# A two-block transformer kernel on one core: TensorE's loops written out, the forget attention's third weight split halved, shared far score tiles, and the last sums through TensorE

### What is the reference?

```python
def first_block(x, ...):
    xn = rms(x); fq, fk, fv, f_logit, nq, kc, ..., gates = split(xn @ w_in)
    o_a = fox_attention(rms(fq), rms(fk), fv, log_sigmoid(f_logit + bias))  # 8 heads of 128
    #   s = q k^T * scale + c[q] - c[k], causal;  p = softmax(s);  o = p v
    o_b = nsa_attention(...)                                                # 8 heads, 3 branches
    x = x + (sigmoid(gate_a) * (o_a @ w_up_fox) + sigmoid(gate_b) * (o_b @ w_up_nsa)) @ w_out
    return x + (silu(rms(x) @ w_gate) * (rms(x) @ w_up)) @ w_down           # hidden 5632

def second_block(x, ...):
    h = concat(meta_tokens (16), x)                                         # 272 tokens
    h = h + rmsnorm(attention_mixer(rmsnorm(h)))                            # 8 kv heads
    h = h + rmsnorm(gla_mixer(rmsnorm(h)))                                  # 4 heads, 2 directions
    return h[16:]

def gla_chunked(q, k, v, g):       # chunks of 64; decays exp(cumsum of g), g <= 0
    # score of query t and key s: sum_d q[t,d] * k[s,d] * exp(b[t,d] - b[s,d])
```

### Which lines change?

1. **TensorE's program has no loops.** All of its `with pe.Fori(a, b)` become Python's `for i in range(a, b)`. The other engines keep theirs. TensorE's waits then compare with constants, and the registers, their arithmetic and the branches are gone. Its listed program grows from 8494 rows to 15181.
2. **Forget attention.** In the loop ACT does the first half of the third split before the exponentials and the second half after them; DVE does the first half between mask and weights. On ACT, in the loop's body, before:

Eight matmuls stand behind the norm's last one. The diff, cut to its core:

```diff
-        def split_hi(act, U, n, i, size=HB * P, tails=None):
+        def split_hi(act, U, n, i, size=HB * P, tails=None, halves=(0, 1)):
-            for h in range(2):
+            for h in halves:
...
+        Y_PE, Y_DVE, Y_STORE = (0, 1, 2, 4), (3, 5, 6, 7), (0, 1, 3, 2, 4, 5, 6, 7)
...
-        lkr = [[(0, (n + 1) * GLA_C) for n in range(GC)], [(n * GLA_C, T) for n in range(GC)]]
+        lkr = [[(0, GLA_C), (0, P), (0, P + GLA_C), (P, T)], [(0, P), (GLA_C, T), (P, T), (P + GLA_C, T)]]
+        lqf = [lk[:, 0, GC - 1, :, 0:P], lk[:, 1, 0, :, P:T]]
+        lke = [[(0, GLA_C), (0, P), (0, P + GLA_C), (0, T)], [(0, T), (GLA_C, T), (P, T), (P + GLA_C, T)]]
...
             for t in range(2):
-                for n in range(GC):
-                    own = n // 2 == t
-                    pair(psS[t][:, n * GLA_C:(n + 1) * GLA_C], 0 if n // 2 >= t else 1, n, t)
-                    if own:
-                        pair(psS[t][:, T + (n % 2) * GLA_C:T + (n % 2 + 1) * GLA_C], 1, n, t)
+                for n in (2 * t, 2 * t + 1):
+                    pair(psS[t][:, n * GLA_C:(n + 1) * GLA_C], 0, n, t)
+                    pair(psS[t][:, T + (n % 2) * GLA_C:T + (n % 2 + 1) * GLA_C], 1, n, t)
+                for c in range(2):
+                    pe.matmul(psS[t][:, (1 - t) * P:(2 - t) * P], lk[:, t, 2 - t, c, t * P:(t + 1) * P],
+                              lqf[t][:, c, :], start=c == 0, stop=c == 1)
...
-            with pe.Fori(1, GLA_H) as h:
+            for h in range(1, GLA_H):
                 gla(h)
...
+            for m, b in zip(Y_PE, y_banks):
+                pe.matmul(b, ident, X[:, 2 * m:2 * m + 2, 0:T], start=True, stop=False)
+            for m, b in zip(Y_PE, y_banks):
+                pe.wait_ge(y_prod, m + 1)
+                pe.matmul(b, ident, y[:, 2 * m:2 * m + 2, 0:T], start=False, stop=True).then_inc(y_pe, 1)
...
+            for n, (m, b) in enumerate(zip(Y_PE, y_banks)):
+                act.wait_ge(y_pe, n + 1)
+                act.activation(X[:, 2 * m:2 * m + 2, 0:T], b, ACT.Copy).then_inc(y_act, 1)
...
-            for m in Y_POOL:
-                pool.wait_ge(y_prod, m + 1)
-                pool.tensor_tensor(X[:, 2 * m:2 * m + 2, 0:T], X[:, 2 * m:2 * m + 2, 0:T],
-                                   y[:, 2 * m:2 * m + 2, 0:T], ALU.add).then_inc(y_pool, 1)
...
                 fox_square(act, h, U_FOX, 4, 0, qr)
+                split_hi(act, U_FOX + 2, 4, h, halves=(0,))
                 fox_exp(act, h - 1)
-                split_hi(act, U_FOX + 2, 4, h)
+                split_hi(act, U_FOX + 2, 4, h, halves=(1,))
...
-                if not first:
-                    fox_softmax(dve, cf, h - 1)
-                if not first:
-                    fox_weights(dve, cf, h - 1)
                 if first:
                     lo_block(dve, 7)
                 else:
-                    split_lo(dve, u[2], 4, h)
+                    fox_softmax(dve, cf, h - 1)
+                    split_lo(dve, u[2], 4, h, halves=(0,))
+                    fox_weights(dve, cf, h - 1)
+                    split_lo(dve, u[2], 4, h, halves=(1,))
```

More of the change, by code:

```diff
@@ L232, in split_hi, with split_lo @@
                    .then_inc(hi_ready, 1)
-        def split_lo(dve, U, n, i, size=HB * P):
-            for h in range(2):
+        def split_lo(dve, U, n, i, size=HB * P, halves=(0, 1)):
+            for h in halves:
                 b = 2 * U + h
@@ L785, in program @@
         y_gain, y_prod = sem("y_times_gain"), sem("y_times_rms")
-        y_sum, y_pool = sem("y_plus_x"), sem("y_plus_x_pool")
-        Y_POOL, Y_DVE, Y_STORE = (0, 3), (1, 2, 4, 5, 6, 7), (1, 0, 2, 4, 3, 5, 6, 7)
+        y_sum, y_pe, y_act = sem("y_plus_x"), sem("y_plus_x_pe"), sem("y_plus_x_copied")
+        y_banks = [b[:, :].rearrange("p (k n) -> p k n", k=2) for b in (psS[0], psS[1], psT[0], psT[1])]
+        Y_PE, Y_DVE, Y_STORE = (0, 1, 2, 4), (3, 5, 6, 7), (0, 1, 3, 2, 4, 5, 6, 7)
         U_AT = U_END1
@@ L1207, in gl_exponents @@
                 dk = lk[:, s, n, :, k0:k1]
+                if n == (GC - 1, 0)[s]:
+                    far = lcum[:, s, :, P:P + 1].broadcast_to([P, 2, P])
+                    if s == 0:
+                        dve.tensor_tensor(lqf[0], lcum[:, 0, :, P + 1:T + 1], far, ALU.subtract)
+                    else:
+                        dve.tensor_tensor(lqf[1], far, lcum[:, 1, :, 0:P], ALU.subtract)
                 if s == 0:
@@ L1226, in gl_exps @@
             for n in range(GC):
-                k0, k1 = lkr[s][n]
+                k0, k1 = lke[s][n]
                 ins = act.activation(lk[:, s, n, :, k0:k1], lk[:, s, n, :, k0:k1], ACT.Exp,
@@ L1239, in gl_decayed @@
                                   .broadcast_to([P, GC, 2, META]), ALU.mult)
+            dve.scalar_tensor_tensor(out=lqf[s], in0=lqk[:, 0:2, (1 - s) * P:(2 - s) * P], scalar=1.0 / 16,
+                                     in1=lqf[s], op0=ALU.mult, op1=ALU.mult)
             for n in range(GC):
@@ L1385, in pe_second @@
                 mm_unit(pe, U_AO + s, 4, 0, A2, TM)
-            with pe.Fori(1, 4) as i:
+            for i in range(1, 4):
                 for s in range(4):
@@ L1460, in pe_second @@
                 mm_unit(pe, U_GO + s, 4, 0, A2, 2 * T)
-            with pe.Fori(1, 3) as i:
+            for i in range(1, 3):
                 for s in range(4):
@@ L1892, in _ @@
             for n, m in enumerate(Y_STORE):
-                if m in Y_POOL:
-                    sp.wait_ge(y_pool, Y_POOL.index(m) + 1)
+                if m in Y_PE:
+                    sp.wait_ge(y_act, Y_PE.index(m) + 1)
                 else:
@@ L1928, in fox @@
             def fox(h):
-                first = isinstance(h, int)
+                first = isinstance(h, int) and h == 0
                 u = [(U_FOX + s, 4, h) for s in range(4)]
@@ L1966, in _ @@
             fox(0)
-            with pe.Fori(1, FOX_H) as h:
+            for h in range(1, FOX_H):
                 fox(h)
@@ L1997, in pair @@
             def pair(i):
-                first = isinstance(i, int)
+                first = isinstance(i, int) and i == 0
                 g = 0 if first else (i - 1) // 2
@@ L2072, in _ @@
                     nsa_values(pe, 7, 1)
-            with pe.Fori(2, 5) as i:
+            for i in range(2, 5):
                 for s in range(4):
@@ L2078, in _ @@
             pe.wait_ge(na_olo, NSA_H)
-            with pe.Fori(0, 4) as i:
+            for i in range(0, 4):
                 for s in range(4):
@@ L2100, in _ @@
                     hidden(0, True)
-                    with pe.Fori(1, n_h // 2) as i:
+                    for i in range(1, n_h // 2):
                         hidden(i)
                 else:
-                    with pe.Fori(0, n_h // 2) as i:
+                    for i in range(0, n_h // 2):
                         hidden(i)
```

### What does the profiler show before the change?

One profiled execution on the slowest core, in us unless ns is written; L12 is line 12 of the kernel. 1 busy time (PEld: TensorE's weight loads), 2 busy tenths in 40 slices (PEclk: granted clock), 3 DMA queues, 4 the chain that ended last, 5 costly groups with the idle time before them and its releaser, 6 DMA issues.

```text
span 2461.2 us, 43726 instructions
## 1 busy us (share of the span) xinstructions
PE 2424.1 (98%) x15970; PEld 2211.0 (90%) x15970; DVE 1608.5 (65%) x2432; ACT 1177.0 (48%) x1658; POOL 91.4 (4%) x117
## 2 busy tenths in 40 slices
PE   9999999999999999999999999999999989999997
PEld 7888999999998888888888888999999979999986
DVE  7777867755666666566656666555565466766755
ACT  6555554534645444334443445554454354545542
POOL 0000000000001000000000001000000100000001
PEclk9999999999999999999999999999999999999998
DMA  6545884466666666666666656655555535645553
GB/s 250 163 159 160 224 234 103 122 170 183 178 191 184 188 187 198 189 179 186 189 196 179 186 166 200 174 140 158 144 153 133 163 107 155 165 129 151 154 154 103
DMA packets 750265, 415.08 MB, mean 169 GB/s; under 512 B 44368, under 2 KB 738640, under 8 KB 750160
## 3 DMA queue, kind: packets, MB, share of 16 engines
q1 hardware_dynamic: 749328, 411.29, 59.1%
q10 hardware_dynamic: 832, 2.36, 0.3%
HBM read 408.35 MB, written 2.10 MB: 167 GB/s over the span
## 4 chain that ended last, share of the span: by engine, by line
PE 90%; DVE 4%; ACT 3%; issue 2%; DMA 1%; ACTq 0%; DVEq 0%; SPq 0%
PE ps_unit L253 31%; PE ps_unit L255 16%; PE ps_unit L258 11%; PE ps_unit L260 11%; PE ps_unit L259 11%; DVE w_lo L238 1%; ACT w_hi L231 1%; PE ps_score L1037 1%; PE ps_norm L882 0%; PE ps_out L882 0%; DMA raw<-in_w_fox 0%; PE ps_score L655 0%; DVE work L370 0%; PE ps_score L600 0%; PE ps_score L656 0%
## 5 line engine op out<-in xcount | busy, mean ns | idle before, releaser
L238 DVE TENSOR_TENSOR w_lo<-raw,w_hi 128x1024 fp32r<-128x1024 f32 (+1 forms) x748 | 876.6, 1213 | 216.9 <-ACT w_hi L231 216.6
L231 ACT ACTIVATE w_hi<-raw 128x1024 fp32r<-128x1024 f32 (+1 forms) x768 | 776.6, 1042 | 425.6 <-PE ps_unit L260 220.4
L253 PE MATMUL ps_unit<-a_hl,w_hi 128*128 128x512 f32 x1840 | 651.7, 396 | 4.7 <-DVE w_lo L238 3.3
L253 PE MATMUL ps_unit<-b_hl,w_hi 128*128 128x512 f32 x1792 | 629.5, 394 | 0.6 <-DVE w_lo L238 0.6
L255 PE MATMUL ps_unit<-a_hl,w_lo 128*128 128x256 f32 x1840 | 516.1, 280 | 0.0
L255 PE MATMUL ps_unit<-b_hl,w_lo 128*128 128x256 f32 x1792 | 502.6, 280 | 0.0
L253 PEld LDWEIGHTS ps_unit<-a_hl,w_hi 128*128 128x128 f32 x1840 | 345.5, 188 | 89.4 <-issue 10.2
L253 PEld LDWEIGHTS ps_unit<-b_hl,w_hi 128*128 128x128 f32 x1792 | 336.5, 188 | 77.1 <-DVE w_lo L238 0.9
L258 PE MATMUL ps_unit<-b_hl,w_hi 128*128 128x272 f32 (+1 forms) x1376 | 401.6, 292 | 1.1 <-DVE w_lo L238 0.7
L260 PE MATMUL ps_unit<-b_hl,w_lo 128*128 128x272 f32 (+1 forms) x1376 | 396.2, 288 | 0.0
L259 PE MATMUL ps_unit<-b_hl,w_hi 128*128 128x272 f32 (+1 forms) x1376 | 394.3, 287 | 0.0
(11 more groups left out here) (392 smaller groups left out, 2106.4 us busy)
## 6 DMA issues: line engine op xcount, KB each, us to landing
raw<-in_attn_w_in SPq DMA_DIRECT2D x96, 512.0 KB, 4.9
raw<-in_gla_w_in SPq DMA_DIRECT2D x96, 512.0 KB, 4.7
raw<-in_w_in SPq DMA_DIRECT2D x88, 512.0 KB, 4.8
raw<-in_w_ffn_gate SPq DMA_DIRECT2D x88, 512.0 KB, 4.5
raw<-in_w_ffn_up SPq DMA_DIRECT2D x88, 512.0 KB, 4.6
raw<-in_w_fox SPq DMA_DIRECT2D x64, 512.0 KB, 4.3
raw<-in_w_ffn_down SPq DMA_DIRECT2D x64, 512.0 KB, 4.7
raw<-in_w_out SPq DMA_DIRECT2D x32, 512.0 KB, 4.4
```

Of the source, the lines that this page charges most:

```text
L231: act.activation(hi[:, b % 4, 0:size], raw[:, b % 8, 0:size], ACT.Copy)\
L238: dve.tensor_tensor(lo[:, b % 4, 0:size], raw[:, b % 8, 0:size], hi[:, b % 4, 0:size], ALU.subtract).then_inc(lo_ready, 1)
L253: pe.matmul(dst.rearrange("p (a n) -> p a n", a=2), wh, x2[:, :, k0 + k, 0:T], start=start and k == 0, stop=False)
```

### What were the times without the change?

| | |
|---|---|
| median of 3 executions | 2463.26 us |
| the profiled execution's own time | 2463.02 us |
| its span in the trace | 2461.2 us |
| TensorE busy | 2424.1 us (98%) |
| VectorE busy | 1608.5 us (65%) |
| ScalarE busy | 1177.0 us (48%) |
| GpSimd busy | 91.4 us (4%) |
| mean busy share of the DMA engines over queue 1 | 59.1% |

### What happened to the run time?

The kernel needs nearly the same time, 0.33% less.

| | us |
|---|---|
| before, median of 7 | 2463.26 (2462.27 to 2464.33) |
| after, median of 7 | 2455.07 (2454.63 to 2455.27) |
| ratio, 95% interval | 0.9967 (0.9956 to 0.9978) |
| profiled execution after, its span | 2455.25, 2453.5 |

8.2 us less, 0.33%. The prediction said 2456.3, between 2452.5 and 2460.5, and faster with a chance of 0.7: it held, 1.2 us too high. The profiled executions are 7.8 us apart, 2463.02 and 2455.25, and their spans 7.7.

The account below looks back on a forecast made before the run. TensorE, busy 98% of the span, was taken to bound the kernel. From 2463.02 us, 0.4 (late semaphores), 1.0 (forget attention), 3.6 (far tiles) and 2.0 (end) came off: 2456.0 us profiled, median 2456.3, range 2452.5 to 2460.5.

Parts of the forecast that it names:

- TensorE is the bound: Whole kernel: TensorE is busy 98% of the span; other engines matter only where it waits and at the two ends.
- Branches cost nothing, fetches cost nothing: TensorE's written-out loops: 0 us saved at branches, 0 us taken for some 57 more code packets, 0.5 us at most.
- Rival (a): TensorE's some 50 loop ends each cost their 208 ns, so another 10 us would go: 2446 us; chance 4%.
- rival (b): TensorE's straight code stalls at fetches, as in the network; at 0.25 us a fetch the time is 2470.5 us; chance 7%.
- The answer to late semaphores: Loops outside the forget attention: TensorE starts 0.08 us sooner at some seven real waits; 0.4 us, ends 0 and 1.3.
- The forget attention: Third split in halves: TensorE's wait moves from `w_lo` to the weights, shrinking from 0.52 to 0.34 us; 1.0 us saved.
- The far tiles: Scores of `gla`: shared far tiles make 48 matmuls 40 a head, 0.11 us each; 3.6 us for four heads.
- Rival (c): In `gla` the far tiles gain nothing, a far matmul costing double or a score wait appearing: 2459.9 us; chance 8%.
- The end: Last sums: DVE finishes 3.4 us sooner, but the stores then touch one another, so 2.0 us saved; ends 0.5 and 3.4.
- (d): Forget attention and end give nothing: the moved wait is as long, the stores begin no earlier; 2459.3 us; chance 15%.
- (e): The waits go whole: 2.1 us more in the forget attention and 1.4 at the end; 2452.8 us; chance 10%.
- fox: The forget attention's term, the third split in halves: 0.17 us in each of six iterations, 1.0 us; at most 3.1.

Follow-up runs that it names:

- f2_table_early: The changed kernel with ACT's table for the exponentials loaded before the square of the queries, while ACT waits for them: 2452.90 us, 2.2 us under the changed kernel.

### Why was the prediction right, step by step?

**TensorE is the bound.** Right. Work taken from it in `gla` came off in full; work moved on other engines counted only at its six waits and at the end.

**Branches cost nothing, fetches cost nothing.** Right. In the network TensorE now runs straight code through what were loops. Its stretch from 700 to 1400 us after, then the same work before, from 702 to 1402 (columns as above):

```profile
700.00:1400.00 700.00, 699.38 (x4006) 613.33 (x4005) 457.25 (x594) 295.80 (x363) 13.85 (x17) 1.00 0.67 188
```

```profile
702.00:1402.00 700.00, 699.38 (x4006) 613.32 (x4005) 457.24 (x594) 295.80 (x364) 13.84 (x17) 1.00 0.65 188
```

699.38 us and 4006 matmuls in both; from 684 to 1483 us there are 36 packets of code in place of 12. The count of all packets was put at 125 to 127 and is 126. Rival (a) would have shown 10 us, rival (b) 14 us the other way; both fell. The Trainium skill's advice to unroll (Runtime: NRT & Kernel Launch, Instruction fetch mechanics) is borne out in its sign by the 2.3 us of the loops alone, but not by the stall at a taken branch that it gives as the reason: these two rows have none. It speaks of a branch whose target has to be fetched; with 12 packets in the whole stretch these loops' code was not fetched anew each time, so that case did not arise here.

**The answer to late semaphores: mis-sized, in two ways.** The 0.4 us taken is 0.48 us from 389 to 684 us, near enough. The term left out what else writing out moves: the boundaries of code packets, and with one of them a load that ACT issues. That brought 0.73 us more in this trace and took 0.33 at another transfer. The end of 1.3 us given for the term held for what it named (0.55 us with the network), not for the part alone, 2.3 us.

**The forget attention: right in its mechanism, mis-sized by 0.1 us an iteration.** ACT, DVE and TensorE in the changed kernel, to lay beside the earlier trace rows:

```profile
103.06 1.05 ACT L231 ACTIVATE w_hi<-raw 128x1024 fp32r<-128x1024 f32 x1
104.12 1.28 ACT L476 ACT_TABLE_LOAD   x1
...
106.22 0.19 ACT L478 ACTIVATION_READ_ACCUMULATOR work<-work 128x1 f32 x1
```

```profile
104.14 1.23 DVE L238 TENSOR_TENSOR w_lo<-raw,w_hi 128x1024 fp32r<-128x1024 f32 x1 [0.88 <-ACT w_hi L231]
...
106.91 0.28 DVE L485 TENSOR_SCALAR work<-work 128x128 f32<-128x128 f32 x1
```

```profile
107.25 0.33 PE L441 MATMUL ps_turn<-con,work 128*128 128x128 f32 x1
107.42 0.27 PE L442 MATMUL ps_turn<-con,work 128*128 128x128 f32 x1
107.52 0.27 PE L443 MATMUL ps_turn<-con,work 128*128 128x128 f32 x1
107.55 0.48 PE L253 MATMUL ps_unit<-a_hl,w_hi 128*128 128x512 f32 x1
```

The wait moved to the weights, as the prediction said, and is 0.26 to 0.29 us in the six iterations (foretold 0.34). What was off is small and twofold: the prediction let the transposes take 0.33 us before the next unit, but that unit's first matmul starts 0.30 us after the first transpose, 0.03 after the third, and the exponentials came 0.05 us sooner than worked out. 0.27 us an iteration in place of 0.17: 1.66 us in place of 1.0. Since the next unit can start 0.03 us after the third transpose, the old wait too was larger than the 0.52 us worked out: 0.55 to 0.61 us in each of the six. So the prediction's upper end, 3.1 us, was too low as well: `f2_table_early`, in which the wait is gone, has 1.7 + 2.1 = 3.8 us in its trace.

**The far tiles: right.** In a later head of the changed kernel, the chain's pieces in place of the 5.30 us for 48 matmuls of the earlier trace rows:

```profile
2319.29 1.73 PE ps_score L1040 x16
2321.02 0.50 PE ps_score L1048 x4
2321.52 1.73 PE ps_score L1040 x16
2323.25 0.50 PE ps_score L1048 x4
```

40 matmuls in 4.46 us. Those with 64 columns are 0.108 us apart, those with 128 are 0.125 us: not the same, as taken, but nearly. That is 5.30 - 4.46 = 0.84 us a head, and the landmarks say the same, 3.4 us in all. Rival (c), a far matmul at double price, fell. DVE's additions cost nothing that TensorE saw.

**The end: the stream was mis-sized.** The first store left 4.93 us after the norm's last matmul (foretold 4.98), DVE's last sum was out at 2448.57, 7.3 us after its first product. But the eight stores took from 2446.02 to 2452.60 us (columns as above), without a standstill:

```profile
2446.02:2452.60 6.58, 1.01 (x3) 0.18 (x1) 2.55 (x5) 1.19 (x2) 0.00 (x0) 0.80 0.95 320
2447.00:2451.00 4.00, 0.03 (x1) 0.00 (x0) 1.57 (x3) 0.60 (x1) 0.00 (x0) 0.87 1.05 355
```

The 365 GB/s of the earlier trace rows are the rate in the middle; over the whole stream it is 320, since the first microsecond runs at some 290 and the last half microsecond, from 2452.1 us, at 23. 6.58 us in place of 5.75 are 0.83 us more; what a store needs beside its transfer was 0.9 us ahead of the stream and 0.4 behind it, 0.2 less than the 1.5 taken. Together that is the difference between 2.0 and 1.4 us. Rivals (d) and (e) fell: both places gave something, neither gave all.

**Luck in the sum.** Steps were off by -0.2 (far tiles) and -0.6 (end) on one side, by +0.7 (fox), +0.7 (the gate's load) and +0.3 (first loads) on the other, with -0.4 in the second attention and +0.3 in small shifts. That they left 0.8 us is partly chance: the gate's load and the copies of the second attention stand in no term of the sum. Fox, far tiles and end each lay within their ends, but those were wide (0 to 3.1, 0 to 3.6, 0.5 to 3.4).

### What carries over to other kernels?

Lay two traces over one another at an event that both have equally often, and read where the distance grows: a change of 0.3% can be taken apart to 0.1 us, which its time alone can't. When work is put ahead of a chain that an engine waits for, look at what stands first in that chain: the table load could be taken out of it altogether for 2.1 us in the trace, more than the 1.7 of the reordering. When code is laid out anew, look at which transfers its packets then meet: here one place won 0.7 us by it and another lost 0.3. And at a kernel's end count back from the last store's issue first: an earlier stream gains no more than the backlog that this store finds.

### What did the runs show of the hardware?

- Of 574 issues of DMAs other than the big weight loads, by SP and ACT in fourteen traces, 23 took 1.2 to 2.2 us, and each of them had a 16 KB packet of TensorE's code starting within 0.24 us of its own start; all others took at most 0.76 us. The issuing engine's next instruction waited. Four issues with such a packet were not held up, so it is not enough by itself, and no run moved a packet alone.
- TensorE answered a late `w_lo` after 0.131 us in a loop and after 0.055 us written out; at the transposes, where one wait stands alone, it answered after 0.056 us in both. That the further wait behind the late one makes the difference is a reading.
- A table load between two of ACT's operations kept them 1.41 us further apart, of which the load's own record is 1.28 us.
- fp32 matmuls of 64 and of 128 columns are 0.108 and 0.125 us apart: twice the columns for 16% more time.
- 64 and 190 empty instructions on TensorE, without a semaphore, left one record more in the trace and no packet of code more.
